# A hybrid decoder layer on one core: routed experts as dense products in place of row gathers, causal attention in units

## Chip, core and metric

The kernel runs on one core of a Trainium2 chip. A core has a matrix engine (TensorE, PE in the rows; PEld is its weight load), three engines for elementwise work (VectorE or DVE, ScalarE or ACT, GpSimd or POOL) and a queue engine (SyncE, SP). Each runs its own list of instructions strictly in the order in which the program was written, and they meet only through semaphores. Sixteen DMA engines move data between the memory of the chip (HBM) and the on-chip buffer. TensorE writes only to PSUM, eight banks of 512 float32 columns by 128 partitions.

The metric is the device time of one execution in microseconds (us), the median of three runs.

## What is computed

One layer is run over 1072 token rows: 16 meta tokens, 1024 prompt tokens and 32 sample tokens (8 sequences of 4). All arrays are float32. The rows stand in nine tiles of 128, the last of which holds 48.

```python
def hybrid_layer(x, pos, ...):
    h = rmsnorm(x, norm1_g)
    q, k, v, p = jnp.split(h @ w_in, ...)            # 1024 -> 4 * 512
    q = rope(rmsnorm(q, q_norm_g), pos); k = rope(rmsnorm(k, k_norm_g), pos)
    att = diff_attn(q, k, v, ...)                    # 4 heads, a = softmax_0 - lam * softmax_1, causal
    att = rmsnorm(att, subln_g) * (1.0 - lam_init)
    pool_y, pool_new = pool_mix(p, ...)
    x = x + jnp.concatenate([att, pool_y], -1) @ w_out
    return x + peer(rmsnorm(x, norm2_g), w_query, sub_keys, w_u, w_v), ...

def peer(x, w_query, sub_keys, w_u, w_v):            # per token t, 8 heads h
    q = (x @ w_query).reshape(..., 8, 2, 128)
    s = einsum('thcd,hcnd->thcn', q, sub_keys)       # two lists of 128 scores per head
    sv, si = top_k(s, 16)
    cand = sv[:, :, 0, :, None] + sv[:, :, 1, None, :]
    top, sel = top_k(cand.reshape(..., 256), 16)
    eidx = si0[sel] * 128 + si1[sel]                 # 16 of 16384 experts per head
    gate = softmax(top)
    a = gelu(einsum('td,thkd->thk', x, w_u[eidx])) * gate
    return einsum('thk,thkd->td', a, w_v[eidx])
```

So each token takes 128 experts, each with one row of `w_u` and one of `w_v` (1024 float32 each; the two arrays are 67.1 MB each).

## The kernel before

**Head.** For each tile, x is multiplied by `w_in` (PE, L539 and L547, 32 products of 128x128 by 512 columns), normed, rotated and stored; keys and values of all tiles stay on chip. Then `w_query` is folded with the sub keys into one routing matrix (L601, DVE L1074), `w_out` is loaded and scaled (L1098).

**Loop over tiles.** One list of 128 steps, one per expert pick, serves a tile. In step k, POOL issues an indirect DMA (L516) that gathers for each of 128 tokens its k-th expert, the `w_u` row and the `w_v` row side by side, 8 KB a token; five buffers (`ring`, printed as `big` and `slot`) take turns. DVE multiplies the first half with the normed token and sums (L1383), ACT applies gelu and the gate and spreads the result on a diagonal (L957, L968, L971), and PE multiplies that diagonal with the second half into `Y` (L790, two products of 512 columns). `slot_free` from that product lets POOL gather again into the buffer. The last tile is folded, so that its 48 rows use 64 steps.

Between these steps the class `Plan` lays, by step numbers, all the work of the next tile: scores (L622), masks (DVE L1114), exponentials (ACT L871), transposes (L650), their copies from PSUM (ACT L883), values (L663), projection (L728), routing (L748), ranking (DVE L1220 to L1287) and gates. Every tile but the first computes the scores against all 1024 keys under a mask. The attention of the 32 sample rows (L684 to L710, with a page of cached keys and values per load) lies beside the routing of tile 0, ahead of the first gather.

In the names of the rows, `S` is the two PSUM tensors of scores, `T` the transposes, `Y` the sums, `work` the buffers of scores and their exponentials, `diag` the diagonals, `in_wuv` the joined expert arrays.

Of the kernel before, what the change touches and what calls it, by code (L numbers as in the profile page):

```python
# [44 lines left out]
NEXP = NK * NK  # L62
# [3 lines left out]
SLOTS = 5  # L66
GRP = 4
SW = PAST + ROWS8

FOLD = 64  # L70
ROWSF = FOLD + ROWS8
TOPU = 10

_SHORT = -PICKS % SLOTS
_LONG = (PICKS - _SHORT * (SLOTS - 1)) // SLOTS
SLOT = [s for i in range(_LONG + _SHORT) for s in range(SLOTS - 1 if 10 <= i < 10 + _SHORT else SLOTS)]
USE = [SLOT[:k + 1].count(SLOT[k]) for k in range(PICKS)]
KVBUF = 3  # L80
EARLY = 1


class Plan:

    head0, headw = 1, 10  # L90


    scores, scale, exp = (0, 1, 2, 3), (4, 5), (6, 6)
    combine, flip, evac, values = (8, 9), (10, 11, 12), (11, 12, 12), (12, 13, 14, 15)
    att = head0 + (HEADS - 1) * headw + values[-1] + 1
    squares, norm, flip_att = att + 1, att + 3, att + 4
    project = flip_att + 1
    x1 = project + 2 * DC
    flip_x1 = (x1 + 1, x1 + 2)
    r2 = x1 + 2  # L100
    route = x1 + 3
    take = (route + DC, route + 2 * DC, route + 3 * DC, route + 4 * DC)
    top = take[0] + 1
    gate = top + 4 * TOPU

    sample0, samplew = take[0], 20
    sample_out = sample0 + samplew * SEQS // GRP
    promote = gate + 1
    residual, x1n_free = 16, 24

    @classmethod
    def head(cls, k, at, h):

        return [i for i, a in enumerate(at) if k == cls.head0 + cls.headw * h + a]
# [20 lines left out]
def build(nc, x, xT, g1T, w_in, gqk, cs, mt, mst, state, w_pool, b_poolT, scaleT, wqT, skT, g2T, g2b, lams,  # L135
          rows01, w_out, subT, mask, mext, msam, ktc, vc, pages, wuv, iota,
          y_all, k_all, v_all, p_last, state_old):
    with ExitStack() as ctx:
        def sb(name, n, dt=F32):
            return ctx.enter_context(nc.sbuf_tensor(name, [P, n], dt))  # L140
# [9 lines left out]
        qp_dram = nc.dram_tensor("qp_dram", [TILES, P, 1024], F32).ap()  # L150


        big1 = sb("big1", 16384)
        big2 = sb("big2", 16384)
        KT = sb("KT", HEADS * KTW)
        V = sb("V", TILES * ATT)
        work = sb("work", 4096)
        h2c = sb("h2c", D)
        g2w = sb("g2w", D)
        maskw = sb("maskw", 512)  # L160
        qpw = sb("qpw", 1024)
        slot5 = sb("slot5", 2 * D)
        ext = sb("ext", 2 * ROWS8 + P)
        emask = sb("emask", ROWS8)
        ident = sb("ident", P)
        fold_id = sb("fold_id", ROWS8)
        diag = sb("diag", SLOTS * P)
        idx_n = sb("idx_n", PICKS, I32)
        idx_c = sb("idx_c", PICKS, I32)
        gate_n = sb("gate_n", PICKS)  # L170
        gate_c = sb("gate_c", PICKS)
        dots = sb("dots", SLOTS)
        gel = sb("gel", SLOTS)
        amp = sb("amp", SLOTS)
        iota16 = sb("iota16", TOPK)
        sm = sb("sm", P)
        pt = sb("pt", SEQS * PAGES, I32)

# [3 lines left out]
        ring = [big1[:, 8192 + 2048 * i:8192 + 2048 * (i + 1)] for i in range(4)] + [slot5[:, :]]  # L182
        att = maskw
        w_route = big2[:, :].rearrange("p (c n) -> p c n", c=DC)
        KT3 = KT[:, :].rearrange("p (h n) -> p h n", h=HEADS)
        V3 = V[:, :].rearrange("p (t n) -> p t n", t=TILES)

# [47 lines left out]
        eps = col(36)  # L235
        coef = col(38, 4)
        nmx = col(42, 4)
        sums = col(46, 4)
        rc = col(50, 2)
        ss4, rs4 = col(52, 4), col(56, 4)  # L240
        ss2, rs2, r2 = col(60), col(61), col(62)
# [285 lines left out]
        def _(pe):  # L527
# [80 lines left out]
            def scores_of(h, u, last, first):  # L608
# [6 lines left out]
                if first and m == 1:  # L615
                    return
# [944 lines left out]
```

## Time and profile before

| | us |
|---|---|
| median of 3 runs (3863.61 to 3881.71) | 3877.81 |
| span of the profiled execution | 3875.0 |
| first gather of the loop is waited for until | 548.5 |
| PE busy | 3198.9 (83%) |
| DVE busy | 2232.6 (58%) |
| ACT busy | 1377.8 (36%) |

The profiled execution gives no other time than its span, from the first to the last instruction; the median of the runs is 2.8 us above it. A busy PE is not a PE at its peak, since the ends of the pipelined products are modelled: the distance from one start to the next in an unbroken stream is the better price. Of the chain of waits each piece is what the end of the program waited for at that time.

### The profile page before, as it was taken

The numbers are of one execution on the slowest core, as the hardware profiler recorded it, in microseconds if no ns is written. First come the engines' busy times: TensorE is split into PE (matmuls) and PEld (weight loads), VectorE is DVE, ScalarE is ACT, GpSimd is POOL, SyncE is SP. The second block draws the span as 40 slices with busy tenths as digits, with TensorE's granted clock in tenths as the row PEclk, the third lists the DMA queues.
The fourth block names the chain that finished last, engine by engine and source line by source line (L and its number), as shares of the span: only waits on it lengthen the run. The fifth ranks groups of instructions, "written<-read, shape, count | busy, mean of one in ns | idle before, by whom it ended". The sixth has DMA issues, their size and how long they took to land.

```text
span 3875.0 us, 28973 instructions
## 1 busy us (share of the span) xinstructions
PE 3198.9 (83%) x7958; PEld 1373.5 (35%) x7958; DVE 2232.6 (58%) x5097; ACT 1377.8 (36%) x3852; POOL 1265.5 (33%) x1107
## 2 busy tenths in 40 slices
PE   7997868897888788878887888788878987789755
PEld 3445534332433243324332433243324332333211
DVE  2223455486549654955496549554965495548633
ACT  1221014433433344334333443344344333443222
POOL 0000014343434333434333434333434343334332
PEclk9998869999999999989999999899999999899899
DMA  5225149999999999989998999899999999799999
GB/s 196 76 78 179 49 173 341 361 371 343 351 356 377 338 350 367 367 333 353 358 361 343 353 354 360 327 351 366 366 344 356 354 361 344 276 360 363 306 260 237
DMA packets 184720, 1207.08 MB, mean 312 GB/s; under 512 B 22232, under 2 KB 22616, under 8 KB 46216
## 3 DMA queue, kind: packets, MB, share of 16 engines
q0 software_dynamic: 155648, 1132.53, 78.4%
q1 hardware_dynamic: 28944, 73.30, 5.4%
q14 instruction: 104, 0.85, 0.1%
q8 instruction: 24, 0.39, 0.0%
HBM read 1191.89 MB, written 14.04 MB: 311 GB/s over the span
## 4 chain that ended last, share of the span: by engine, by line
PE 41%; DVE 24%; DMA 19%; ACT 10%; issue 6%; DVEq 0%; POOL 0%; SPq 0%; ACTq 0%; PEldq 0%; POOLq 0%
PE Y L790 22%; DMA big<-in_wuv,idx_c 14%; DVE big L1383 9%; DMA slot<-in_wuv,idx_c 5%; PE S L622 3%; PE Y L547 3%; PE S L547 3%; DVE qpw L1223 3%; PE S L748 2%; ACT work L871 2%; DVE qpw L1220 2%; DVE slot L1383 2%; PE S L728 2%; ACT L957 2%; ACT diag L971 1%
## 5 line engine op out<-in xcount | busy, mean ns | idle before, releaser
L790 PE MATMUL Y<-big,diag 128*128 128x512 f32 (+1 forms) x3540 | 1820.2, 642 | 530.8 <-ACT diag L971 523.0
L516 POOL DMA_INDIRECT big<-in_wuv,idx_c x885 | 1031.8, 1166 | 2014.0 <-PE Y L790 1702.2
L1383 DVE CUSTOM_DVE_ANT_0 big<-big,h2c 128x1024 f32<-128x1024 f32 (+1 forms) x885 | 1082.2, 1226 | 915.8 <-DMA big<-in_wuv,idx_c 829.3
L790 PEld LDWEIGHTS Y<-big,diag 128*128 128x128 f32 (+1 forms) x3540 | 637.4, 194 | 1559.4 <-ACT diag L971 876.0
L957 ACT ACTIVATE gel<-dots 128x1 f32<-128x1 f32 (+1 forms) x1088 | 219.6, 202 | 1748.4 <-DVE dots L1383 1718.7
L790 PE MATMUL Y<-slot,diag 128*128 128x512 f32 (+1 forms) x812 | 415.3, 636 | 59.4 <-ACT diag L971 57.9
L971 ACT ACTIVATE diag<-ident,amp 128x128 f32<-128x128 f32 x1024 | 411.0, 401 | 33.3
L1383 DVE CUSTOM_DVE_ANT_0 slot<-slot,h2c 128x1024 f32<-128x1024 f32 (+1 forms) x203 | 248.7, 1225 | 195.3 <-DMA slot<-in_wuv,idx_c 184.9
L968 ACT ACTIVATE amp<-gel,gate_c 128x1 f32<-128x1 f32 (+1 forms) x1088 | 320.5, 295 | 35.3
L516 POOL DMA_INDIRECT slot<-in_wuv,idx_c x203 | 214.8, 1058 | 328.7 <-PE Y L790 305.9
L748 PE MATMUL S<-big,work 128*128 128x512 f32 x576 | 296.3, 602 | 0.8 <-ACTq L886 0.8
L790 PEld LDWEIGHTS Y<-slot,diag 128*128 128x128 f32 (+1 forms) x812 | 156.7, 203 | 313.7 <-issue 175.4
L748 PEld LDWEIGHTS S<-big,work 128*128 128x128 f32 x576 | 110.3, 193 | 135.9 <-issue 134.3
L622 PE MATMUL S<-KT,qpw 64*128 64x512 f32 (+1 forms) x272 | 149.7, 634 | 6.4 <-PEq L131 6.4
L1223 DVE FIND_INDEX8 qpw<-qpw,work 128x8 uint32<-128x128 f32 (+1 forms) x432 | 138.0, 330 | 0.0
L1220 DVE MAX8 qpw<-work 128x8 f32<-128x128 f32 (+1 forms) x432 | 127.0, 329 | 12.2 <-ACTq L945 9.3
L1114 DVE CUSTOM_DVE_ANT_0 work<-S,maskw 128x1024 f32<-128x1024 f32 (+1 forms) x72 | 80.6, 1119 | 79.6 <-PE S L622 55.8
L547 PE MATMUL Y<-big 128*128 128x512 f32 x256 | 113.2, 600 | 4.7 <-issue 4.7
L547 PE MATMUL S<-big 128*128 128x512 f32 x256 | 111.2, 592 | 0.0
L883 ACT ACTIVATE work<-T 128x512 f32<-128x512 f32 (+1 forms) x95 | 55.2, 581 | 148.7 <-PE T L650 116.3
L663 PEld LDWEIGHTS O<-V,work 128*128 128x128 f32 x520 | 78.9, 193 | 65.4 <-issue 65.4
L497 POOL TENSOR_TENSOR big<-big 128x1024 f32<-128x1024 f32 x9 | 17.1, 1897 | 246.1 <-DMA big<-in_xT 246.1
(174 smaller groups left out, 2026.4 us busy)
## 6 DMA issues: line engine op xcount, KB each, us to landing
big<-in_wuv,idx_c POOLq DMA_INDIRECT x885
big<-in_w_in SPq DMA_DIRECT2D x8, 1024.0 KB, 11.0
big<-in_wqT SPq DMA_DIRECT2D x4, 2048.0 KB, 7.8
big<-in_xT SPq DMA_DIRECT2D x9, 512.0 KB, 3.4
big<-in_x SPq DMA_DIRECT2D x9, 512.0 KB, 4.5
big<-in_mt SPq DMA_DIRECT2D x9, 512.0 KB, 5.1
qp_dram<-big SPq DMA_DIRECT2D x9, 512.0 KB
qpw<-qp_dram SPq DMA_DIRECT2D x9, 512.0 KB
```

Source lines behind the costliest of these rows:

```text
L516: pool.indirect_dma_start(ring[SLOT[k]][0:r, :], None, wuv, bass.IndirectOffsetOnAxis(ap=idx_c[0:r, k:k + 1], axis=0)).then_inc(landed[SLO ...
L547: mm = pe.matmul(zbank[q], hxT[par][:, c * P:(c + 1) * P], w_in_sb[:, q, c, :], start=(c == 0), stop=(c == DC - 1))
L622: mm = pe.matmul(S[c][:, m * 512:m * 512 + w], qT[r, h, :], KT3[r, h, m * 512:m * 512 + w], start=True, stop=True)
L748: mm = pe.matmul(route_bank[q], aT[:, c * P:(c + 1) * P], w_route[:, c, q * 512:(q + 1) * 512], start=(c == 0), stop=(c == DC - 1), skip_g ...
L790: mm = pe.matmul(Y[0:w, m * 512:(m + 1) * 512], diag[0:r, s * P:s * P + w], ring[s][0:r, D + m * 512:D + (m + 1) * 512], start=(k == 0), s ...
L957: act.activation(gel[0:r, s:s + 1], dots[0:r, s:s + 1], ACT.Gelu).then_inc(act_own, 1)
L968: act.activation(amp[0:r, s:s + 1], gel[0:r, s:s + 1], ACT.Copy, scale=gate_c[0:r, k:k + 1])\
L971: act.activation(diag[0:r, s * P:s * P + w], (ident if r == P else fold_id)[0:r, 0:w], ACT.Copy, scale=amp[0:r, s:s + 1]).then_inc(diag_re ...
L1114: dve.tensor_tensor_reduce(out=[e0, e1][c][:, w], in0=S[c][:, w], in1=mask_sb[:, w], scale=-(QK ** -0.5), scalar=3e38, op0=ALU.add, op1=AL ...
L1220: dve.max(values[:, g, lo:lo + 8], source[:, g, :]).then_inc(dve_own, 1)
L1223: dve.max_index(indices[:, g, lo:lo + 8], values[:, g, lo:lo + 8], source[:, g, :])\
L1383: dot = dve.tensor_tensor_reduce(out=ring[s][0:r, 0:D], in0=ring[s][0:r, 0:D], in1=h2c[0:r, :], scale=1.0, scalar=0.0, op0=ALU.mult, op1=A ...
```

## The change

The gathers, the dots on DVE and the diagonals go. Instead every expert is multiplied with every token, and a table G (128 first keys by 128 second keys, per token) that holds the gates at the picked experts and zeros elsewhere weights the result.

- The tiles form three teams with 256, 384 and 448 token columns (tile 8 counts as 64). Each team runs over the 128 first keys c. `pre`: 8 products of `wu_ring` (128 experts of key c) with the normed tokens of the team (`h2A`, `h2B`), as wide as the team. `bend`: gelu on ACT. `gate`: DVE multiplies with G. `post`: after 8 keys, for each tile of the team and each half of 512 columns, 8 products with `wv_ring`, summed in PSUM and added to `acc` by DVE. `w_u` and `w_v` are thus read once per team, three times in all, by SP in loads of 512 KB.
- G is made for four tokens at a time: DVE compares a row of numbers with the two picked keys (`hot`, 8 instructions), PE multiplies the two (`gmm`, 4 products of 128 columns), ACT copies the result to `stage`, POOL stores 2 MB blocks to HBM (`gst`), and SP reads them back in pieces of 512 bytes. There are 64 such batches of four tokens for tiles 0 and 1, and 208 for the others.
- Ranking and tables of tiles 0 and 1 are made before the first team runs (`EARLY_RANK`, `EARLY_TABLE`); those of the next team are spread over the steps of the one that runs (`SIDE`).
- Attention has lost the loop that it lay in. It runs first, in units (a tile and a head) with the keys up to the tile's end alone, pipelined over slots: slot s scores unit s, combines unit s-1, transposes and multiplies unit s-2. Projection and routing of a tile follow its four units in fixed slots (`tails`). The sample attention runs ahead of it by itself.

```diff
+TEAMS = ((0, 1), (2, 3, 4), (5, 6, 7, 8))
+BLK = 8
+WU, WV = 3, 12
+GBAT = 4
+GROW = 32
+FIRST_V = 3
...
+def value_steps(team, c):
+    s, nu = c % BLK, len(units(team))
+    k = BLK - FIRST_V
+    return range(max(s - FIRST_V, 0) * nu // k, max(s + 1 - FIRST_V, 0) * nu // k)
...
 pool:
-                    pool.indirect_dma_start(ring[SLOT[k]][0:r, :], None, wuv,
-                                            bass.IndirectOffsetOnAxis(ap=idx_c[0:r, k:k + 1], axis=0)
 sync:
+            for k in range(total + BLK):
+                g, c = divmod(k, NK)
+                if k < total:
+                    if k >= WU:
+                        sp.wait_ge(u_ready, k - WU + 1)
+                    sp.dma_start(wu_ring[:, D * (k % WU):D * (k % WU + 1)], wuT[c]).then_inc(wu_in[k % WU], 16)
+                    if c % 4 == 0:
+                        table_load(g, c // 4)
+                if k % BLK == 3:
+                    for j in range(k - 7, k + 1):
...
+                        sp.dma_start(wv_ring[:, D * (j % WV):D * (j % WV + 1)], wv[j % NK])\
 tensor, attention:
+            for s in range(SLOTS):
...
+                if s < UNITS:
+                    scores_of(s)
+                if 0 <= s - 2 < UNITS:
+                    flips(s - 2)
+                    values(s - 2)
+                for t, part in tails(s):
+                    if part == 2:
+                        project(t)
+                    if part == 4:
+                        route(t, 0)
+                    if part == 5:
+                        route(t, 1)
 tensor, experts:
-                for m in range(2):
-                    mm = pe.matmul(Y[0:w, m * 512:(m + 1) * 512], diag[0:r, s * P:s * P + w],
-                                   ring[s][0:r, D + m * 512:D + (m + 1) * 512],
+            def pre(g, c):
+                k, w = g * NK + c, width(TEAMS[g])
...
+                if k >= 2:
+                    pe.wait_ge(gl_ready, k - 1)
+                for d in range(DC):
+                    mm = pe.matmul(ub[k % 2][:, 0:w], wu_ring[:, D * (k % WU) + d * P:D * (k % WU) + (d + 1) * P],
+                                   h2_view(g)[:, d, :], start=(d == 0), stop=(d == DC - 1))
+                mm.then_inc(u_ready, 1)
+            def post(g, b, i):
...
+                if i == 0:
+                    pe.wait_ge(st_ready, BLK * (gblk + 1))
+                if k >= 2:
+                    pe.wait_ge(v_done, k - 1)
+                for j in range(BLK):
...
+                    mm = pe.matmul(vb[k % 2][0:r, :], st_view(g, b, j)[:, at:at + r],
+                                   wv_ring[:, D * slot + 512 * m:D * slot + 512 * (m + 1)],
+            for g, team in enumerate(TEAMS):
+                for c in range(NK):
+                    pre(g, c)
...
+                            post(back // NBLK, back % NBLK, i)
+                    for what in SIDE[g][c]:
+                        task(*what)
 scalar, attention:
+                if s < UNITS:
+                    exps(s)
+                if 0 <= s - 2 < UNITS:
+                    evacs(s - 2)
 scalar, experts:
+            def bend(g, c):
+                act.wait_ge(u_ready, k + 1)
+                if k >= 2:
+                    act.wait_ge(st_ready, k - 1)
 vector:
-                dot = dve.tensor_tensor_reduce(out=ring[s][0:r, 0:D], in0=ring[s][0:r, 0:D], in1=h2c[0:r, :],
+            def gate(g, c):
...
+                dve.wait_ge(gl_ready, k + 1)
+                dve.tensor_tensor(st_view(g, c // BLK, c).rearrange("p (b n) -> p b n", b=nb),
+                                  gl[:, lo:lo + w].rearrange("p (b n) -> p b n", b=nb), table, ALU.mult)\
+                    for j in range(GBAT):
...
+                        dve.tensor_scalar(hot_view(k, 0)[:, s], iota128[:, :], at[:, tok:tok + 1], None, ALU.is_equal)
+                        hm = dve.tensor_scalar(hot_view(k, 1)[:, s], iota128[:, :], at[:, P + tok:P + tok + 1],
+                                               at[:, 2 * P + tok:2 * P + tok + 1], ALU.is_equal, ALU.mult)
```

Of the places that the prediction speaks of, the first is PE's list in the expert stage. Before, in the middle of a tile, the two products of a pick (L790, from a gathered buffer) alternate with pieces of the next tile's attention:

```order
L650 MATMUL T<-ident,work 128x128 x4
L622 MATMUL S<-KT,qpw 128x512
L790 MATMUL Y<-big,diag 128x512 x2
L663 MATMUL O<-V,work 128x128 x2
L622 MATMUL S<-KT,qpw 128x512
L790 MATMUL Y<-slot,diag 128x512 x2
```

Now, in the third team, PE's list at the same stage (L980 is `pre`, four keys in a row, then L1001, `post`, one or two halves of a tile behind each key):

```order
L980 MATMUL S<-h2A,wu_ring 128x448 x32
L1001 MATMUL S<-wv_ring,ST 128x512 x8
L980 MATMUL S<-h2A,wu_ring 128x448 x8
L1001 MATMUL S<-wv_ring,ST 128x512 x16
L980 MATMUL S<-h2A,wu_ring 128x448 x8
```

The attention has left this stage, and both products of an expert stand on PE where one stood.

The second place is ACT's list in the attention. Before, the exponentials of a head (L871) lie among the three small steps of each pick:

```order
L971 ACTIVATE diag<-ident,amp 128x128
L871 ACT_TABLE_LOAD
L871 ACTIVATE work,sm<-work,sm 128x1024 x2
L957 ACT_TABLE_LOAD
L957 ACTIVATE gel<-dots 128x1
```

Now, in the fourth of the slots of tile 6, ACT has the exponentials of unit s (L1092, 896 keys), then the copies of the transposes of unit s-2 (L1103), then the copies of the routing scores (L1132) and of the next tile's transposed attention:

```order
L1092 ACT_TABLE_LOAD
L1092 ACTIVATE big,sm<-big,sm 128x896 x2
L1103 ACTIVATE big<-T 128x512
L1103 ACTIVATE big<-T 128x384
L1132 ACTIVATE big<-Y 128x512 x2
L1103 ACTIVATE attT<-T 128x512
```

And PE's list in a slot of the units with 640 keys: scores of unit s (L851), transposes and values of unit s-2 (L870, L883), then half of a routing (L925):

```order
L851 MATMUL S<-KT,qpw 128x512 x2
L851 MATMUL S<-KT,qpw 128x128 x2
L870 MATMUL T<-ident,big 128x128 x5
L883 MATMUL O<-V,big 128x128 x5
L925 MATMUL Y<-big,h2T 128x512 x16
```

So within a slot the transposes of unit s-2 stand behind the scores of unit s on PE, and their copies behind the exponentials of unit s on ACT.

## Rows read from the trace of the kernel before

**Rows 1.** The page: busy share of each engine, then busy tenths in 40 slices.

```profile
PE 3198.9 (83%) x7958; PEld 1373.5 (35%) x7958; DVE 2232.6 (58%) x5097; ACT 1377.8 (36%) x3852; POOL 1265.5 (33%) x1107
...
DMA  5225149999999999989998999899999999799999
GB/s 196 76 78 179 49 173 341 361 371 343 351 356 377 338 350 367 367 333 353 358 361 343 353 354 360 327 351 366 366 344 356 354 361 344 276 360 363 306 260 237
```

**Rows 2.** DMA queues: packets, MB, share of 16 engines; one load, KB, us to landing.

```profile
q0 software_dynamic: 155648, 1132.53, 78.4%
q1 hardware_dynamic: 28944, 73.30, 5.4%
...
big<-in_wqT SPq DMA_DIRECT2D x4, 2048.0 KB, 7.8
```

**Rows 3.** Waits: engine and line, what it waited for, us, times, longest.

```profile
POOL big L516 <- PE Y L790: 1702.2, 847, 9.3
...
DVE big L1383 <- DMA big<-in_wuv,idx_c: 829.3, 498, 6.3
```

**Rows 4.** Windows: stretch, length, busy (instructions) PE, PEld, DVE, ACT, POOL, clock, DMA, GB/s.

```profile
100.00:200.00 100.00, 97.00 (x294) 48.33 (x293) 26.29 (x51) 19.43 (x32) 5.69 (x3) 1.00 0.22 78
300.00:400.00 100.00, 72.83 (x384) 53.83 (x383) 39.77 (x78) 12.88 (x32) 0.00 (x0) 0.81 0.46 164
1600.00:2000.00 400.00, 337.52 (x779) 139.44 (x778) 257.50 (x587) 158.83 (x449) 152.53 (x133) 0.95 0.93 353
```

**Rows 5.** Chain of waits, start, us, what: four small DVE operations, unbroken products.

```profile
47.42 0.91 DVE big L1041 x4
...
69.42 13.73 PE S L547 x32
...
327.55 31.46 PE S L601 x256
```

**Rows 6.** Chain of waits: end of the folding, sample values, end of the sample attention, first gather.

```profile
361.38 2.75 DVE big L1098 x4
...
449.42 4.03 PE Y L710 x24
...
502.21 7.58 PE Y L710 x24
...
537.40 0.70 DVE work L1209
...
542.22 6.28 DMA big<-in_wuv,idx_c
```

**Rows 7.** Groups by shape: the costs of an attention unit; count, busy us, mean ns, idle before.

```profile
L1114 DVE CUSTOM_DVE_ANT_0 work<-S,maskw 128x1024 f32<-128x1024 f32 x64 | 78.2, 1223 | 69.7 <-PE S L622 46.1 <-PEq L634 23.4
L871 ACT ACTIVATE work<-work,sm 128x1024 f32<-128x1024 f32 x64 | 73.5, 1148 | 1.4
L871 ACT ACT_TABLE_LOAD x32 | 41.1, 1283 | 0.6
L883 ACT ACTIVATE work<-T 128x512 f32<-128x512 f32 x91 | 54.1, 595 | 141.6 <-PE T L650 109.1 <-PE T L718 16.6 <-PE T L739 15.7
L650 PE MATMUL T<-ident,work 128*128 128x128 f32 x260 | 40.3, 276 | 9.6 <-DVEq L1151 9.6
```

**Rows 8.** Timeline of PE: the same six routing instructions before and after a pause.

```profile
437.03 2.81 PE L748 MATMUL S<-big,work 128*128 128x512 f32 x6
443.57 0.48 PE L693 MATMUL T<-ident,h2c 128*128 128x128 f32 x1 [3.74 <-DVE h2c L1184]
...
444.27 5.15 PE L748 MATMUL S<-big,work 128*128 128x512 f32 x6
```

**Rows 9.** Groups by shape on DVE: the dots, one operation of the ranking, a small one.

```profile
L1383 DVE CUSTOM_DVE_ANT_0 big<-big,h2c 128x1024 f32<-128x1024 f32 x832 | 1017.3, 1226 | 797.1 <-DMA big<-in_wuv,idx_c 710.5 <-issue 48.5 <-DVE sm L1114 6.4
...
L1243 DVE TENSOR_TENSOR work<-work,qpw 128x512 f32<-128x512 f32 x72 | 49.8, 692 | 2.5
...
L1142 DVE TENSOR_SCALAR work<-work,sm 128x128 f32<-128x128 f32 x4 | 1.1, 286 | 0.1
```

More of the change, by code:

```diff
@@ new lines, in table_tasks, with merged @@
+def table_tasks(t):
+    out = []
+    per = GROW // GBAT
+    for b in range(BATCHES[t] + 2):
+        if b < BATCHES[t]:
+            out.append(("hot", t, b))
+        if b >= 2:
+            out.append(("gmm", t, b - 2))
+            if (b - 2) % per == per - 1:
+                out.append(("gst", t, (b - 2) // per))
+    return out
+def merged(a, b):
+    out, i, j = [], 0, 0
+    while i < len(a) or j < len(b):
+        if j * max(len(a), 1) <= i * max(len(b), 1) and j < len(b):
+            out.append(b[j])
+            j += 1
+        elif i < len(a):
+            out.append(a[i])
+            i += 1
+        else:
+            out.append(b[j])
+            j += 1
+    return out
@@ new lines, in spread, with side_tasks @@
+def spread(tasks, steps):
+    out = [[] for _ in range(steps)]
+    for i, task in enumerate(tasks):
+        out[i * steps // len(tasks)].append(task)
+    return out
+def side_tasks(team):
+    out = [("sc", team[0], 0)] + rank_tasks(team[0])
+    for a, b in zip(team, team[1:]):
+        out += merged([("sc", b, 0)] + rank_tasks(b), table_tasks(a))
+    return out + table_tasks(team[-1])
+SIDE = [spread(side_tasks(TEAMS[g + 1]), 118) + [[]] * 10 if g + 1 < len(TEAMS) else [[]] * NK
+        for g in range(len(TEAMS))]
@@ L989, in _ @@
+            for g in range(len(TEAMS)):
+                for c in range(NK):
+                    bend(g, c)
+                    for what in SIDE[g][c]:
+                        task(*what)
         @block.vector
@@ L1081, in _ @@
             dve.sem_inc(route_w, 1)
+            for c in range(2):
+                dve.sem_inc(s_free[c], 1)
             dve.wait_ge(lam_done, n(lam_done))
@@ new lines, in _ @@
+            for g in range(len(TEAMS)):
+                for c in range(NK):
+                    gate(g, c)
+                    back = g * NBLK + c // BLK - 1
+                    if back >= 0:
+                        for i in value_steps(TEAMS[back // NBLK], c):
+                            add(back // NBLK, back % NBLK, i)
+                    for what in SIDE[g][c]:
+                        task(*what)
+            for i in range(len(units(TEAMS[-1]))):
+                add(len(TEAMS) - 1, NBLK - 1, i)
```

1331 lines of the change are left out of this document (692 added, 639 removed).

## The prediction

> **What bounds the kernel now.** I read the page first. PE is busy 83% of the span, DVE 58%, and the DMA line stands at 9 in nearly every slice of the loop, at 330 to 377 GB/s [rows 1]. The queues say what moves: 1132.53 MB of gathers, against 73.30 MB of everything else [rows 2]. The waits close the ring: POOL waits 1702.2 us for the product that frees a buffer, and DVE, the first to use a gathered row, waits 829.3 us for its landing [rows 3]. So buffers and transfers limit the loop together, and PE's 83% is a stretched figure: in the loop 1.95 matrix instructions are issued per us, in the head 2.9 [rows 4]. The DMA part alone, 1132.53 MB at the 353 GB/s of a window [rows 4] or 3208 us, is most of the loop's 3327 (3875.0 less the 548 of the first gather [rows 6]). The dots lie on DVE and cost PE nothing; PE's share of the expert work is two products a pick.
>
> **The price of a product.** In the head 32 matrix instructions start within 13.73 us [rows 5]. The list has 16 products there, so a float32 product is two instructions: 128x128 by 512 columns take 0.858 us, 1.676 ns a column. In the fold, 128 products of 128 columns take 31.46 us, 1.92 ns a column, with a slow start in it. These two are the bounds for the new widths of 256 to 512; I take the first, since its width is the nearer and the stream as unbroken.
>
> **The expert stage.** `pre`: 128 keys x 8 products x 1088 columns in all teams = 1,114,112 columns, 1867 us. `post`: 16 blocks x 8 keys x 18 halves = 2304 products, 1977 us (the tile of 48 rows pays for 512 columns like the others). Together 3844 us; with the dearer price for `pre`, 4116. This is more than the span of the whole kernel before. What it replaces on PE is 2 x 1088 products or 1867 us that lay beneath the gathers: `post` costs as much as the old diagonals, and `pre` is the dots, moved from an engine with room to the one that is full.
>
> The tables inside the teams: 208 batches x 4 x 128 columns at 1.676 to 1.92 ns, 178 to 204 us on PE; 190.
>
> Beside PE: per key step DVE has one `gate` (up to 448 elements, at most the 0.69 us of 512 [rows 9]), about 0.75 adds of 0.69 us and the side tasks. Ranking a tile: DVE is busy 257.5 us in a 400 us window [rows 4], in which 131 dots at 1.31 us (1.226 [rows 9] and a read-out) take 171; of the other 86 some 26 are attention, so ranking is 60, with gaps 70. One-hot rows: 8 operations of 128 elements, 0.23 us each in sequence [rows 5], 0.29 alone [rows 9]: 1.84 a batch. In the first two teams that is 7 x 70 + 208 x 1.84 + 256 x 0.5 + 160 x 0.69 = 1110 us against PE's 2390. Covered, while PE may run ahead by two to three keys; I leave nothing for it in the mean, and put the hand-overs in the stalls: at each of seven tiles the ranking waits for its scores from HBM and PE for the transposed picks, 7 us each, 49. DMA: 403 MB of weights, 71 MB of tables read and 55 written, 529 MB in 4000 us, a third of what the gathers drew. But SP issues eight 512 KB loads of `w_v` at once (k mod 8 = 3), ahead of the next `w_u`. At 2048 KB in 7.8 us [rows 2] they and their neighbours take some 18 us; PE's four steps without `post` last as long in the first team (4 x 3.43 plus tables), longer in the others. 0 to 8 us a block there; 4 x 16 = 64. Stalls together 110, bounds 0 and 400. Stage: 3844 + 190 + 110 = 4144.
>
> On the clock of that stage: at 97% busy PE was granted 1.00, the upper of its levels of 1.2 and 2.4 GHz, where the fold with its pauses had 0.81 [rows 4]. Full work keeps the full clock there. The Trainium skill ("TensorE: Matmul & The Clock Gate", Part 1) has a rule against a stage like this one: once three cores of a die run dense products, a current limiter takes the die to 13/16 of the clock. With that 3844 us would be 4731, an estimate. The page says too that one or two cores never trip it, and this program runs on one; by the page and by the row nothing is added.
>
> **Head and fold** stay: fold and scaling of `w_out` end at 364.1 [rows 6]. Then the loads for the sample attention (some 2 MB, until now beside tile 0) are waited for: 371.
>
> **Sample attention, alone.** Twelve products per sequence with scores (about 2.6 us between the routing pieces), 12 with values (4.03 us quick, 7.58 slow [rows 6]), DVE's copy between each pair some 0.9 us, a softmax of 7 us for each group of four: 79 us at the quick clock, 130 at the slow. PE pauses after each sequence, so I take 110, with 5 for zeroing and for the store that DVE waits for. Ends at 486. Before, half of it lay beside routing.
>
> **Attention in units.** PE's own work: over four heads of nine tiles there are 176 blocks of 128 keys, each with 0.43 us of scores, 0.11 of transpose (one instruction, 260 for 260 calls [rows 7]) and 0.22 of values: 133 us. Projection and routing are 48 products a tile, 41.2 us; 371 for nine. Sum 504: the floor. But the order of a slot is a chain: PE scores unit s; DVE masks it (0.16 us a block [rows 7]); ACT takes two exponentials (0.29) and only then the copies of unit s-2's transposes (0.15), for which PE waits before the values. Scores 0.43, mask 0.16, exponentials 0.29, copies 0.15, transposes 0.11, values 0.22: 1.36 us a block, and about 2.1 a unit for semaphores and read-outs: 176 x 1.36 + 36 x 2.1 = 315. Projection and routing come behind the values in the same list and so don't fill the gap. In addition per tile 5 us (square roots with two changes of table at 1.28 [rows 7], the turn of the normed tokens through one PSUM bank): 45. And the clock: after a wait of 3.74 us six routing instructions took 5.15 us instead of 2.81 [rows 8]; units of five blocks or more have such a wait, 2 us each for 36 units, 70 (0 to 150). Stage: 371 + 315 + 45 + 70 = 801. Ends at 1287. Ranking of two tiles (140 us of DVE) lies beneath the projections. All of this was nearly free before, beneath the gathers.
>
> **Tables of tiles 0 and 1**: 64 batches at DVE's 1.84, 118, with the barrier, the last 2 MB store and the first loads 135. Ends at 1422.
>
> **Sum.** 1422 + 4144 + 8 (last add and store) = 5574 us of span. The median of the runs shown is 2.8 above the span of before, which is nothing here. Predicted: **5575 us**, 44% slower.
>
> **Rivals.**
> - Attention overlaps better: the engines' lists slip against one another so that PE's pauses shrink, and the stage comes near its floor, 510 to 600. For it: three sets of score buffers. Against: ACT's list as printed. 5330 us.
> - DVE's side tasks come on the path: where a step without `post` is short (3.43 us in the first team) and its ranking tasks take 5, PE soon has used up its lead. If half of DVE's 1110 us were exposed: 6100.
> - The clock is granted at 0.81, as in the fold, through the expert stage: 3844 / 0.81 is 4746, in all 6475. Against: 1.00 at 97% busy.
> - The other side: products in a long stream cost PE one pass instead of two, as the transposes do already, by overlap of consecutive instructions. The expert stage would be 1922 us, the kernel 3650; it decides below 0.48 us a product. Against: the head is such a stream, 32 instructions long, and shows 0.858. The Trainium skill (same page, "Back-to-back issue gap") has 131 ns as the sustained distance of products with 512 columns, less than their 216 alone; by that, as an estimate, a stream would be cheaper still, and the kernel some 2900. The row has 429 ns for each instruction and decides against it for float32.
>
> **How the numbers follow.** Forecast 0.70, its own range 5300 to 5850. Better attention 0.13, exposed side tasks 0.10, low clock 0.04, cheaper products 0.03. The range 5250 to 5900 takes in most of the first two and the lower edge of the third, 0.82. Slower 0.97, faster 0.02, within 0.5% (about what a measurement of this kernel can tell) 0.01: only the last rival leads there, and from below.
>
> **What would show it.** In the profile after: PE at 95% or more and clock 1.00 from about 1420 us to the end, DMA near a third; one step of the third team 12.8 us, a block of it 103. `pre` starts near 1420, later if attention is worse, sooner if better. In the attention PE should be busy two thirds of the time, waiting for ACT's copies. A DVE busy without pause in the first team, with PE waiting for `gl`, would be the side tasks; PE waiting for `wu_ring` or `wv_ring`, the loads. It would be wrong at the root if products of 512 columns came faster than 0.43 us an instruction.

## The result

The changed kernel takes 5593.8 us (three runs, 5593.0 to 5593.8) against 3873.7 us before (four runs, 3863.6 to 3881.7): a ratio of 1.4437, 95% interval 1.4399 to 1.4476. The prediction was 5575 us; it is 0.3% off and inside its own range. The profiled execution spans 5591.2 us. A fourth execution of the changed kernel, at a mean granted clock of 0.597 where the three have 0.95, took 9283.3 us and is left out here.

The page of the changed kernel answers to [rows 1] and [rows 2]: busy time of each engine, PE's busy tenths and granted clock in 40 slices, the two DMA queues, and the chain that ended last by line.

```profile
PE 5170.9 (92%) x16225; PEld 2850.9 (51%) x16225; DVE 1736.1 (31%) x5669; ACT 640.8 (11%) x1211; POOL 101.5 (2%) x100
...
PE   8977777786889999999999999999999999999999
...
PEclk9986888889999999999999999999999999999999
...
q1 hardware_dynamic: 289056, 546.95, 27.8%
q0 software_dynamic: 12016, 106.63, 4.9%
...
PE S L1001 35%; PE S L980 31%; PE Y L925 5%; DMA wu_ring<-in_wuT 4%; PE Y L943 3%; PE Y L905 2%; PE Y L724 2%; PE S L724 2%; PE O L883 2%; PE Y L824 1%; SPq L610 1%; ACT big L1092 1%; DVE hot L1532 1%; PE S L851 1%; DVE big L1395 1%
```

The gathers' 1132.53 MB are gone and with them the full DMA line: the two queues move 654 MB, 117 GB/s in the mean. In their place PE is at nine tenths from the thirteenth slice to the end, and two lines, `post` (L1001) and `pre` (L980), carry 66% of the chain. The bound has gone from transfers to TensorE.

The windows by stage (length; busy time of PE, PEld, DVE, ACT, POOL with their instructions; clock; DMA share; GB/s): sample attention, attention units, first tables, and the three teams.

```profile
364.00:480.00 116.00, 89.31 (x394) 72.70 (x394) 11.23 (x56) 2.35 (x8) 0.00 (x0) 0.62 0.27 88
480.00:1282.00 802.00, 607.38 (x1754) 318.02 (x1754) 293.13 (x876) 208.35 (x418) 15.62 (x29) 0.82 0.10 37
1282.00:1418.00 136.00, 78.17 (x511) 66.63 (x511) 116.14 (x512) 37.40 (x63) 42.03 (x7) 0.90 0.34 136
1418.00:2471.00 1053.00, 967.07 (x3787) 676.04 (x3786) 454.52 (x1687) 118.23 (x238) 9.06 (x17) 0.96 0.48 175
2471.00:3873.00 1402.00, 1398.27 (x4439) 773.48 (x4438) 585.52 (x2093) 142.54 (x256) 11.21 (x21) 1.00 0.40 140
3873.00:5591.00 1718.00, 1706.58 (x4217) 765.45 (x4215) 173.33 (x264) 69.50 (x128) 5.33 (x10) 1.00 0.28 98
```

Where the time went: the 3327 us of the gather loop, beneath which attention and routing lay, became 938 us of attention and first tables that lie beneath nothing, and 4173 us of dense products and tail. What still stops PE stands in its waits (line, what it waited for, us, times, longest):

```profile
PE S L980 <- DMA wu_ring<-in_wuT: 85.0, 17, 10.7
PE T L870 <- ACTq L1105: 77.9, 21, 7.0
PE O L883 <- ACTq L1106: 69.3, 36, 6.7
PE Y L943 <- DVE hot L1532: 43.6, 59, 7.0
PE Y L943 <- ACT stage L1153: 18.9, 2, 9.5
```

The first is the first team's loads, the next two are the chain of the attention units, and the last two the tables: the window 1282 to 1419 us alone has the same 43.6 and 18.9, so both lie wholly in the stage of the first tables. The products themselves, by shape (count, busy us, mean ns, idle before):

```profile
L1001 PE MATMUL S<-wv_ring,ST 128*128 128x512 f32 x4096 | 1792.5, 593 | 0.6 <-DMA wv_ring<-in_wv 0.3
L980 PE MATMUL S<-h2A,wu_ring 128*128 128x448 f32 x2048 | 784.3, 540 | 0.0
L980 PE MATMUL S<-h2B,wu_ring 128*128 128x384 f32 x2048 | 679.5, 487 | 2.2 <-DMA wu_ring<-in_wuT 2.2
L980 PE MATMUL S<-h2A,wu_ring 128*128 128x256 f32 x2048 | 484.5, 393 | 85.9 <-DMA wu_ring<-in_wuT 82.8 <-ACT gl L1199 3.1
...
L1001 PE MATMUL S<-wv_ring,ST 128*48 128x512 f32 x512 | 222.9, 594 | 0.0
```

### The profile page after: what moved, and what is told of

The parts are those of the page before. It is cut to its first block, busy times and chain, and to the rows that moved or that the text cites. A ratio compares the mean times of both kernels' runs of the same rounds, so it can differ in the third digit from the quotient of the medians.

```text
span 5591.2 us, 43610 instructions
## 1 busy us (share of the span) xinstructions
PE 5170.9 (92%) x16225; PEld 2850.9 (51%) x16225; DVE 1736.1 (31%) x5669; ACT 640.8 (11%) x1211; POOL 101.5 (2%) x100
## 4 chain that ended last, share of the span: by engine, by line
PE 86%; DMA 5%; ACT 3%; DVE 2%; issue 2%; SPq 1%; POOL 0%; DVEq 0%; ACTq 0%; PEldq 0%; POOLq 0%
PE S L1001 35%; PE S L980 31%; PE Y L925 5%; DMA wu_ring<-in_wuT 4%; PE Y L943 3%; PE Y L905 2%; PE Y L724 2%; PE S L724 2%; PE O L883 2%; PE Y L824 1%; SPq L610 1%; ACT big L1092 1%; DVE hot L1532 1%; PE S L851 1%; DVE big L1395 1%
## 5 line engine op out<-in xcount | busy, mean ns | idle before, releaser
L1001 PE MATMUL S<-wv_ring,ST 128*128 128x512 f32 (+1 forms) x4608 | 2015.3, 593 | 0.6 <-DMA wv_ring<-in_wv 0.3
L1001 PEld LDWEIGHTS S<-wv_ring,ST 128*128 128x128 f32 (+1 forms) x4608 | 841.5, 183 | 1088.0 <-issue 1060.2
L980 PE MATMUL S<-h2A,wu_ring 128*128 128x256 f32 (+1 forms) x4096 | 1268.7, 467 | 85.9 <-DMA wu_ring<-in_wuT 82.8
L980 PEld LDWEIGHTS S<-h2A,wu_ring 128*128 128x128 f32 x4096 | 787.8, 195 | 544.1 <-issue 404.7
L980 PE MATMUL S<-h2B,wu_ring 128*128 128x384 f32 x2048 | 679.5, 487 | 2.2 <-DMA wu_ring<-in_wuT 2.2
L980 PEld LDWEIGHTS S<-h2B,wu_ring 128*128 128x128 f32 x2048 | 383.3, 191 | 256.0 <-issue 12.9
L1531 DVE TENSOR_SCALAR hot<-iota,pickT 128x128 f32<-128x128 f32 x1088 | 311.7, 286 | 584.5 <-PE Y L943 564.3
L1532 DVE TENSOR_SCALAR hot<-iota,pickT 128x128 f32<-128x128 f32 x1088 | 377.1, 347 | 0.1
L943 PE MATMUL Y<-hot 128*128 128x128 f32 x2176 | 291.6, 281 | 62.5 <-DVE hot L1532 43.6
L943 PEld LDWEIGHTS Y<-hot 128*128 128x128 f32 x2176 | 279.3, 195 | 128.4 <-issue 69.4
L925 PE MATMUL Y<-big,h2T 128*128 128x512 f32 x576 | 270.5, 631 | 1.3 <-ACTq L1126 1.3
L925 PEld LDWEIGHTS Y<-big,h2T 128*128 128x128 f32 x576 | 117.4, 207 | 144.7 <-issue 143.0
L883 PE MATMUL O<-V,big 128*128 128x128 f32 x352 | 87.1, 433 | 69.3 <-ACTq L1106 69.3
L870 PE MATMUL T<-ident,big 128*128 128x128 f32 x176 | 41.3, 360 | 95.9 <-ACTq L1105 77.9
L883 PEld LDWEIGHTS O<-V,big 128*128 128x128 f32 x352 | 76.6, 324 | 80.9 <-ACTq L1106 80.9
```

Source lines behind the costliest of these rows:

```text
L883: mm = pe.matmul(O[:, h * P:(h + 1) * P], aT[:, b * P:(b + 1) * P], V3[:, b, h * P:(h + 1) * P], start=(b == 0), stop=(b == nb - 1 and t < ...
L925: mm = pe.matmul(pj[m], h2T[:, c * P:(c + 1) * P], w_route[:, c, q * 512:(q + 1) * 512], start=(c == 0), stop=(c == DC - 1))
L943: mm = pe.matmul(gb[k % 2][:, s], hot_view(k, 1)[:, s], hot_view(k, 0)[:, s], start=True, stop=True)
L980: mm = pe.matmul(ub[k % 2][:, 0:w], wu_ring[:, D * (k % WU) + d * P:D * (k % WU) + (d + 1) * P], h2_view(g)[:, d, :], start=(d == 0), stop ...
L1001: mm = pe.matmul(vb[k % 2][0:r, :], st_view(g, b, j)[:, at:at + r], wv_ring[:, D * slot + 512 * m:D * slot + 512 * (m + 1)], start=(j == 0 ...
L1531: dve.tensor_scalar(hot_view(k, 0)[:, s], iota128[:, :], at[:, tok:tok + 1], None, ALU.is_equal)
```

## The experiments

All times below are of single runs beside 5593.8 us of the changed kernel, whose three runs lie within 0.8 us, except where an interval is given.

**Half of the `pre` products.**

```
-                for d in range(DC):
+                for d in range(0, DC, 2):
                     mm = pe.matmul(ub[k % 2][:, 0:w], wu_ring[...], h2_view(g)[:, d, :], ...)
```

> This kernel leaves out four of the eight products by which `pre` makes each key's activations (every second 128-row piece of the contraction), and changes nothing else: the same loads, gates, `post` products and tables. The theory of the prediction is that from 1418 us on TensorE alone sets the end. The `pre` products take 1948 us of the changed kernel's trace (784.3 + 679.5 + 484.5), so half of them is 974 us, of which the first team may give some back, because a key there would last 5.1 us in place of 6.9 us and its wait for `wu_ring` is already 82.8 us: 4620 to 4700 us are expected in place of 5593.8. The rival is that the stage is set by the loads of 1 MB a key, or by the gates behind the products: then most of the 974 us turns into waiting and the time stays above 5100 us.

Measured: 4782.0 us, 811.8 less. The groups of `pre` by width in this kernel, and PE's waits:

```profile
L980 PE MATMUL S<-h2A,wu_ring 128*128 128x448 f32 x1024 | 400.3, 541 | 6.2 <-DMA wu_ring<-in_wuT 6.2
L980 PE MATMUL S<-h2B,wu_ring 128*128 128x384 f32 x1024 | 357.9, 496 | 13.1 <-DMA wu_ring<-in_wuT 13.1
...
L980 PE MATMUL S<-h2A,wu_ring 128*128 128x256 f32 x1024 | 277.2, 421 | 138.9 <-DMA wu_ring<-in_wuT 130.0 <-ACT gl L1199 8.9
```

```profile
PE S L980 <- DMA wu_ring<-in_wuT: 149.4, 28, 13.4
...
PE Y L943 <- DVE hot L1532: 71.5, 80, 7.1
```

`pre` takes 1035.4 us in place of 1948.3, 913 less. Waits give back some of it: 64 us for `wu_ring` and 28 for the one-hot rows. The theory stands, and the rival (above 5100 us) falls: what leaves TensorE leaves the end. The expected 4620 to 4700 missed by 82 us: it allowed at most some 80 us to be given back, all of it by the loads of the first team. It had not thought of the clock either: in the first team, now with more pauses, the products of 256 columns have a mean of 421 ns where they had 393.

**The loads in another order.** SP's list, one or two `wv` loads at a time:

```
-                    if c % 4 == 0:
+                    if c % 4 == 0 and k > 0:
                         table_load(g, c // 4)
-                if k % BLK == 3:
-                    for j in range(k - 7, k + 1):
+                    if k == 2:
+                        table_load(0, 0)
+                if True:
+                    for j in {3: (k - 7, k - 6), 4: (k - 6, k - 5)}.get(k % BLK, (k - 5,) if k % BLK not in (1, 2) else ()):
```

> The orders on the SP queue alone are changed: the `wv` loads go out one or two at a time in place of eight at once every eighth key, and the first table load stands behind the loads of the first three keys. TensorE waited 85.0 us for `wu_ring`, 17 times, nearly all in the first team. Theory A, it waits because the `wu` load stands behind a burst of eight `wv` loads in one queue and the first behind a table load: the wait falls below 15 us and the time by 60 to 85 us, to 5509 to 5534 us. Theory B, the first team asks for more bytes than the transfers give (1 MB and a table share in 6.9 us): the wait stays above 60 us and the time within 25 us of 5593.8.

Measured: 5472.2 us, 121.6 less. The first team's `pre` in this kernel, and the window 1440 to 2400 us first of this kernel, then of the changed one:

```profile
L982 PE MATMUL S<-h2A,wu_ring 128*128 128x256 f32 x2048 | 463.7, 381 | 9.4 <-ACT gl L1201 5.4 <-DMA wu_ring<-in_wuT 4.0
```

```profile
1440.00:2400.00 960.00, 955.93 (x3767) 655.33 (x3767) 459.10 (x1697) 116.38 (x234) 8.21 (x16) 1.00 0.53 188
```

```profile
1440.00:2400.00 960.00, 890.46 (x3527) 624.26 (x3526) 443.21 (x1649) 112.13 (x225) 8.00 (x15) 0.96 0.48 174
```

Theory A holds: the same bytes, at 188 GB/s now, no longer make PE wait (4.0 us in place of 85.0), so the order was the cause, not the rate. The gain is larger than the wait, and the rows say by what: 81 us of the wait; 21 us because without the pauses the clock of the window is 1.00 instead of 0.96 (484.5 us of products became 463.7); 19 us because PE's two waits for the table copies (the last row of the waits above) are not in this run. The last has another cause, told below.

**The copies ahead of the exponentials**, in ScalarE's attention list:

```
+                if 0 <= s - 2 < UNITS:
+                    evacs(s - 2)
                 if s < UNITS:
                     exps(s)
-                if 0 <= s - 2 < UNITS:
-                    evacs(s - 2)
```

> In ScalarE's order of the attention units the copies of the flipped weights of unit s-2 stand ahead of the exponentials of unit s, in place of behind them; nothing else is changed. Theory A, a slot of the attention is one chain from scores over VectorE's minimum and ScalarE's exponentials to the flips' copies and the values (TensorE waits for ScalarE at the flips 77.9 us and at the values 69.3 us): with the copies ahead, TensorE's flips and values run while VectorE and ScalarE work on unit s, both waits fall below 40 us, and the stage of some 800 us becomes 60 to 150 us shorter: 5444 to 5534 us. Theory B, the slots are set by TensorE's work at the lower clock and by VectorE's routing beside it: the waits move to another name and the time stays within 25 us of 5593.8.

Measured: 5456.7 us, 137.1 less. The two waits and the window of the attention units, now 690 us long:

```profile
PE O L883 <- ACTq L1106: 33.8, 36, 3.7
PE T L870 <- ACTq L1105: 25.9, 21, 4.6
```

```profile
480.00:1170.00 690.00, 574.45 (x1760) 294.69 (x1756) 294.25 (x878) 207.04 (x418) 15.62 (x29) 0.87 0.11 43
```

Both waits fall below 40 us, by 87.5 together, and the clock of the stage rises from 0.82 to 0.87: the first one-hot row starts at 1169.9 in place of 1282.3, 112.4 us sooner. Some 19 us of the rest are again the table copies. Theory A holds: the slot was a chain through ScalarE's order. The slots did not come near the floor of 504 us.

**The scores component by component.**

```
-                for lo in range(0, w, 512):
-                    hi = min(lo + 512, w)
-                    for c in range(2):
+                for c in range(2):
+                    for lo in range(0, w, 512):
+                        hi = min(lo + 512, w)
```

> The score products of a unit are given component by component (all key ranges of component 0, which uses rows 0 to 63 of the operands, then all of component 1 on rows 64 to 127) in place of alternating between the two. In the changed kernel eight instructions of 64x512 took 1.97 us, where eight of 128x512 take 3.4 us. Theory A, alternating products on the two halves of the rows run at the same time: without alternation the eight take about 3.4 us, 22 full-width units' worth of 1.46 us is 32 us, and as the scores lie on the slot's chain the time rises by 15 to 35 us. Theory B, an instruction with 64 rows is cheaper by itself: the eight stay near 2 us and the time within 8 us of 5593.8.

Measured: 5590.7 us. One full-width unit's scores in the chain of waits (start, us, what):

```profile
1033.53 1.99 PE S L851 x8
```

Alternating they took 1.97 us. The stage agrees: from the first score to the last it is 662.7 us (480.0 to 1142.7), where the changed kernel has 662.6 (476.1 to 1138.7). The total alone would not show it, since three other differences nearly cancel in it: this run has neither of the two late table stores told of below (18 us less), its attention begins 4 us later, and from the first team's first `pre` to the second team's it takes 1065 us in place of 1054, for no reason found. Theory A falls, B stands: a float32 instruction with 64 rows is cheaper by itself, 0.25 us for 512 columns, in whatever order it comes.

**An eighth of the products, all else kept.** 
```
-                for d in range(DC):
+                for d in range(1):
                     mm = pe.matmul(ub[k % 2][:, 0:w], wu_ring[...], h2_view(g)[:, d, :], ...)
...
+                    if j > 0:
+                        continue
                     mm = pe.matmul(vb[k % 2][0:r, :], st_view(g, b, j)[:, at:at + r], ...)
```

> This kernel leaves out seven of the eight products of each group, in `pre` and in `post` alike (one 128-row piece of each contraction is left), and keeps every load, gate, copy, table and routing step. It shows what would bound the expert stage if its products cost an eighth: TensorE has then some 480 us of products and 290 us of tables. Theory A, the stage is then set by the loads (403 MB of weights and 75 MB of tables; at 225 GB/s, the densest stretch of this kernel's runs, 2120 us, at 353 GB/s, the densest of the kernel before, 1350 us) or by VectorE (1040 us of routing, table and gate work in the first two teams): the whole lies at 2800 to 3550 us, and TensorE waits mostly for `wu_ring`. Theory B, something else holds the stage near its length (waits between the engines at each key): above 4000 us.

Measured: 3134.2 us. GB/s in 40 slices, and the two longest waits of PE:

```profile
GB/s 216 75 94 110 186 61 34 44 44 27 34 41 41 41 20 41 115 135 276 304 350 339 344 362 342 285 262 275 315 272 297 290 312 363 372 352 343 361 338 253
```

```profile
PE S L980 <- DMA wu_ring<-in_wuT: 376.9, 102, 13.7
PE Y L943 <- DVE hot L1534: 218.1, 152, 7.0
```

Theory A holds: freed of its products, the stage runs into the loads, at up to 372 GB/s as the gathers did [rows 1], and into VectorE's one-hot rows. PE's waits of 85 and 44 us have become 377 and 218. PE's third wait is for VectorE too, 121.5 us for its adds to `acc`. With products at an eighth of their number the kernel would end 740 us before the gathers' 3873.7: its loads, gates, tables and exposed attention would not make it lose. The price of the products does.

**The products in bfloat16.** The weights are cast on the chip, `wu` by ScalarE and `wv` by GpSimd; the rings, `ST` and the loaded rows become bfloat16, and the loads follow one per key. The core of it:

```
+            wu_ring = sb("wu_ring", WU * D, BF16, of=two)
+            wv_ring = sb("wv_ring", 2 * BLK * D, BF16, of=two)
+            ST = sb("ST", 2 * BLK * width(TEAMS[-1]), BF16, of=two)
...
+                act.activation(wu_ring[:, at], wu_in32[:, at], ACT.Copy).then_inc(wu_cast, 1)
...
+                pool.tensor_copy(wv_ring[:, D * (k % (2 * BLK)):D * (k % (2 * BLK) + 1)],
+                                 wv_in32[:, D * (k % WU):D * (k % WU + 1)]).then_inc(wv_cast, 1)
...
-                pe.wait_ge(wu_in[k % WU], n(wu_in[k % WU], 16))
+                pe.wait_ge(wu_cast, k + 1)
```

> The whole computation, with the operands of `pre` and `post` (expert weights, normalised rows, gated activations) in bfloat16 and sums still in float32; routing, gates and attention stay in float32. The weights are cast on the chip: ScalarE casts each `wu` row block and GpSimd each `wv` row block from a float32 ring, and VectorE writes the gated activations as bfloat16; the `wv` ring holds sixteen blocks and is loaded one per key. The theory of the prediction is that the price of the float32 product makes the change slower (3844 us of products): at an estimated quarter of that price (961 us) TensorE is no longer the bound, and the loads or VectorE (1040 us in the first two teams) set the stage: 2800 to 3400 us, faster than the 3873.66 us of the kernel before. The rival is that the dense form loses by its other work, the casts included (ScalarE and GpSimd each have 384 of them at some 1.0 and 1.9 us by the nearest rows): above 3874 us.

Measured: 3306.7 us, a ratio to the kernel before of 0.855 (0.8496 to 0.8603). PE's longest waits:

```profile
PE Y L954 <- DVE hot L1554: 231.9, 145, 8.4
PE S L1012 <- DVE acc L1632: 199.7, 54, 22.0
```

The theory holds and the rival falls: with cheaper products the same dense form, casts and all, is faster than the gathers, and what stops PE most is VectorE. The loads in this kernel go out one per key and the first table load behind the third key, as in the experiment on the loads; so an order that was worth 121.6 us in float32 is in this time too, beside the 2165 us from the float32 kernel with that order (5472.2) to this one.

**Both together**: the edits of the bfloat16 kernel and of the copies ahead of the exponentials.

> The kernel with bfloat16 products and, beside that, ScalarE's copies of the flipped weights ahead of the next unit's exponentials in the attention stage (137 us in the float32 kernel). The attention stage and the expert stage follow each other, so theory A has the gains add up: 110 to 150 us below the bfloat16 kernel of the same call. Theory B, what the attention gives is lost again where the expert stage, now not bound by TensorE, waits for loads that start no earlier: under 60 us.

Measured: 3190.0 us, ratio 0.8248 (0.8196 to 0.8301): the fastest form found, 116.7 us below the one without the reordering. The attention's own share had been 112.4 us, so the gains add up. PE's timeline in its third team (start, us, line) and the page's first line:

```profile
2708.17 3.62 PE L1012 MATMUL S<-wv_ring,ST 128*128 128x512 bf16 x16
2711.62 1.68 PE L991 MATMUL S<-h2A,wu_ring 128*128 128x448 bf16 x8
```

```profile
PE 2431.1 (76%) x10849; PEld 1393.8 (44%) x10849; DVE 1889.3 (59%) x5669; ACT 993.1 (31%) x1595; POOL 481.0 (15%) x493
```

From 2708.17 to 2711.62 sixteen products of 512 columns: 0.216 us each, a quarter of the 0.858 us of [rows 5]. The Trainium skill ("FP8 and Floating Point Precision", TensorE Precision Notes) has true float32 as four passes through the array; by that the ratio would be 4, and the trace has 3.97.

**The `wv` casts on ScalarE.** 
```
-                pool.tensor_copy(wv_ring[...], wv_in32[...]).then_inc(wv_cast, 1)
...
+                act.activation(wv_ring[...], wv_in32[...], ACT.Copy).then_inc(wv_cast, 1)
...
                     bend(g, c)
+                    cast_v(g * NK + c)
```

> The kernel with bfloat16 products and the copies ahead of the exponentials, with the casts of the `wv` blocks moved from GpSimd to ScalarE, behind the gelu of the same key. In that kernel VectorE was busy 1889 us where the float32 kernel has 1736 us for the same 5669 instructions (its gates on 128x448 911 ns in one stretch of the last team in place of 626), and it is busy over 80% of the first two teams. Theory A, GpSimd's casts slow VectorE where they run side by side: VectorE's busy time falls to 1730 to 1770 us and the time by 60 to 150 us from 3190 us. Theory B, it is the traffic of the loads or the bfloat16 output of the gates: VectorE stays above 1850 us, and the time stays within 40 us or rises, as ScalarE has some 400 us more work.

Measured: 3265.7 us, ratio 0.8446 (0.8397 to 0.8495): 75.7 us slower than with GpSimd. The gates of the third team, first with the casts on GpSimd, then on ScalarE, with that kernel's first line and PE's longest wait:

```profile
L1617 DVE TENSOR_TENSOR ST<-gl,gring 128x448 bf16<-128x448 f32 x128 | 114.2, 893 | 284.9 <-ACT gl L1210 283.2
```

```profile
L1617 DVE TENSOR_TENSOR ST<-gl,gring 128x448 bf16<-128x448 f32 x128 | 80.0, 625 | 414.2 <-ACT gl L1202 414.2
```

```profile
PE 2457.6 (75%) x10849; PEld 1399.8 (43%) x10849; DVE 1715.8 (53%) x5669; ACT 1345.6 (41%) x1979; POOL 94.0 (3%) x109
```

```profile
PE S L983 <- ACT gl L1202: 241.5, 101, 9.3
```

Here each theory got half. VectorE does come back from 1889 to 1716 us, so GpSimd's casts were what slowed it. But the time rose: 174 us of VectorE's busy time were worth less than the delay of the gelus, which now stand behind two casts a key in ScalarE's list, and for which PE waits 241.5 us in place of 84.4. What sets the end in the first two teams of the bfloat16 form, the hand-overs between PE, ScalarE and VectorE or VectorE's work itself, was not separated further.

**Both reorderings in float32**: the edits of the loads and of the copies ahead of the exponentials.

> The float32 kernel with both reorderings, the loads spread over SP's list and the copies ahead of the exponentials in the attention. The two act in stages that follow each other: 121.6 and 137.1 us add up to 259 us, less some 16 us of two late store issues that only the trace of the changed kernel shows: 5330 to 5360 us. If instead the attention's gain had come from a shared cause with the loads, the sum would stay above 5420 us. Either way the dense float32 form stays far above the 3873.66 us of the kernel before.

Measured: 5370.9 us, 11 above the expected stretch. The table stores' issues on GpSimd in this kernel (least, median and longest, ns; first and last start):

```profile
L673 POOL DMA_DIRECT2D g_dram<-stage x34: 531/533/19693, 1187.7 to 3549.0; - x34
```

One issue took 19.7 us, and PE waited 9.5 us for a table copy behind it. The changed kernel's trace has two such and that of the eighth of the products one; the other float32 traces have none. From the first product of the tables to the first `pre` the four traces without one take 115.4 to 115.5 us, the two with one 124.9, and the changed kernel with two 133.8: some 9 us for each. With 112 us for the attention, 102 for the loads and one such issue in place of two, 5593.8 becomes 5371 or so: the gains add up. Why an issue is at times that late was not found.

## Why the prediction was right

Step by step, as the prediction put it, in us:

| step | predicted | measured |
|---|---|---|
| start of the sample attention | 371 | 373 |
| sample attention | 115 | 107 |
| attention in units | 801 | 802 |
| tables of tiles 0 and 1 | 135 | 136 |
| expert stage | 4144 | 4161 |
| last add and store | 8 | 12 |
| span | 5574 | 5591 |

**The price of a product** carried 3844 of the 5575 us (less than the span before, 3875; only with the dearer price, 4116, does the prediction's "more than the span" hold), and it came from one row of the head, 32 instructions in 13.73 us [rows 5]. The changed kernel's timeline in the first team, with one idle time in brackets:

```profile
1472.04 5.38 PE L980 MATMUL S<-h2A,wu_ring 128*128 128x256 f32 x16 [3.11 <-ACT gl L1199]
...
1481.81 7.03 PE L1001 MATMUL S<-wv_ring,ST 128*128 128x512 f32 x16
1488.67 3.62 PE L980 MATMUL S<-h2A,wu_ring 128*128 128x256 f32 x16
```

From 1481.81 to 1488.67 are 16 instructions, 0.429 us each, as in the head. The page's group of `post` has a mean of 593 ns instead: the durations of pipelined products overlap, so the price must be taken from starts in an unbroken stretch. The narrower width costs the same per column: 3.46 us for 16 of 256 columns, 1.69 ns a column. Half of `pre` taken away (half_pre) moved the end by as much, less what waits and the clock gave back.

**The stalls**, 110 in the sum, are 127 by the same subtraction (4161 - 3844 - 190). The 64 us for the loads of the first team are 72 (82.8 less the first wait of 10.7), and a load order without bursts removes them (loads); beside them stand those 10.7 us at the very start, which the prediction had not named: SP's list held the first `wu` loads behind the first table load. The clock's share in the pauses was missing too: behind a wait of 3.11 us the 16 instructions above took 5.38 us instead of 3.62, as [rows 8] had shown for routing. Not every such wait costs that: with the scores component by component PE waits 3.10 us at the same place, and the 16 instructions take 3.69.

**The tables of tiles 0 and 1** came out right, 135 and 136, in part by luck. Some 18 us of the 136 are the two late stores, which the sum does not have; without them the stage is about 118, which is the sum's term for DVE alone, and its 17 us for the barrier, the last store and the first loads were not spent there. PE's wait for the first loads stands in the expert stage, the 10.7 us above.

**The attention stage** came out to the microsecond, and that is luck: two of its terms were wrong in opposite ways. The chain of one full-width slot (eight blocks), start, us, what:

```profile
1029.52 1.97 PE S L851 x8
...
1031.62 1.23 DVE big L1395
...
1033.13 1.23 DVE big L1395
...
1034.52 1.25 ACT big L1092 x2
...
1035.88 0.60 ACT big L1103
...
1036.58 1.13 PE T L870 x4
...
1037.73 0.60 ACT big L1103
...
1038.50 3.78 PE O L883 x16
```

The order is the one foreseen: scores, masks, exponentials, copies and flips, values. The slot takes 12.8 us from 1029.52 to 1042.28, where 8 x 1.36 + 2.1 gave 13.0. But scores are 0.25 us a block, not 0.43, since an instruction with 64 rows does not cost what one with 128 does (scores_apart); and values are 0.47, not 0.22, since they come behind a wait, at a low clock (granted 0.50 from 1038.5 to 1042.3). In this slot both masks stand in the chain, 2.5 us in place of 1.3, and the exponentials take 1.25 us of it in place of 2.3; over the whole stage the masks, exponentials, copies and transposes are each within 10 us of their sums. By line, in the chain of the window 480 to 1282 us, scores have 4.4%, 35 us in place of 76, and values 10.9%, 87 us in place of 39. The allowance of 70 us for the clock was meant for projection and routing, which have 49.6%, 398 us in place of 371, so 27 of it; the values took 49 more than their term. That allowance was itself summed over all 36 units, though it names only those of five blocks or more, which are 20.

**Sample attention**: the clock of its window is 0.62, and the values of every sequence went at the slow price of [rows 6]; here one from the chain of waits:

```profile
444.77 7.58 PE Y L824 x24
```

The scores of six of the eight sequences took 2.9 us, near the quick price, and the softmaxes some 3.5 us in place of 7, so 115 became 107.

**The rivals.** Better overlap in the attention was not there, and its price was too high: the reordering that removes most of PE's waits for ScalarE brings 112 us, not the 200 to 290 of that case. VectorE's side tasks are not exposed in the teams: PE's 43.6 us of waits for one-hot rows lie in the stage of the first tables, where that case had 555 in the first two teams. The clock is 1.00 where PE is full, in the second and third team, and 0.96 in the first. The float32 products came at the price of the head; those in bfloat16 cost a quarter, and with them the other side comes true at 3190 us. The point of decision which that rival gave, 0.48 us a product, was not tried.

## What to carry over

When a change trades gathered bytes for dense arithmetic, price one product from the starts in an unbroken stretch of the old trace, in the type that the new code uses, and multiply by the count: here that one term was 69% of the answer and nearly the whole span before (3844 of 3875 us). If it loses, ask what the stage would cost with the arithmetic taken away, and what a cheaper type does to it; dense experts lose to the kernel before by 44% in float32 and take 14.5% less time than it in bfloat16 (17.5% less with the attention reordered as well). A kernel with gathers and that attention, or with gathers of a cheaper type, was not tried. Work that lay free beneath a transfer-bound loop has to be priced anew once the loop is gone, as a chain in the order of each engine's list.

## What the runs showed of the hardware

- A float32 matrix instruction on 64 rows takes 0.25 us for 512 columns where one on 128 rows takes 0.43, and the order of the two halves plays no part (1.97 and 1.99 us for eight). Fewer columns of weights bring nothing: the 48-column products of `post` have a mean of 594 ns, those with 128 columns 593.
- GpSimd's casts of 128x1024 (1.04 us each) slow VectorE's gates, which read two operands from SBUF: 893 ns in place of 625 on 128x448. The Trainium skill ("SBUF — State Buffer", SBUF: two separate sides) has the two engines share a pair of ports that one holds for a whole instruction, for VectorE's operations with two SBUF inputs among others; the two kernels agree with it. The one-hot rows of the same kernel, with one tensor operand, kept their median beside the casts, but some took up to 3.5 us (least, median and longest, ns; with the casts on ScalarE the longest is 335 ns); what lengthens these was not found:

```profile
L1553 DVE TENSOR_SCALAR hot<-iota,pickT x1088: 269/279/3499, 1168.4 to 2564.0; 128x128 f32<-128x128 f32 x182
```

- The issue of a 2 MB store on GpSimd's queue takes 0.53 us as a rule and now and then 19.7 us (4 of the 238 issues in the seven float32 traces after the change).
